# A two-layer decoder step on one core: score products issued one step earlier, and one gate's sigmoid taken out of the evictions

**Profile.** How to read it: one execution, slowest core, us unless ns; L and a number is a source line. 1 busy time by engine, 2 the same in 40 slices (tenths; PEclk the granted TensorE clock), 3 DMA queues, 4 the chain that set the end, 5 groups by cost and what they waited for, 6 DMA issues and landing times. The chain is left out here.

```text
span 3745.8 us, 63424 instructions
## 1 busy us (share of the span) xinstructions
PE 3319.5 (89%) x22223; PEld 3153.4 (84%) x22223; DVE 1423.2 (38%) x2135; ACT 1358.7 (36%) x2210; POOL 1547.2 (41%) x1036
## 2 busy tenths in 40 slices
PE   5978888863799869999999997999987999999998
PEld 5977877850788869999999996888875999999998
DVE  4044444321055554343333423235435443333332
ACT  2123333410145433443443432333433344443442
POOL 2432222224133322566666662322323266666664
PEclk8969998955799999999999998999998999999999
DMA  4444434332001112344444441110121144444444
GB/s 167 130 140 137 136 118 139 107 142 85 27 31 34 34 58 67 121 136 132 140 150 135 137 150 58 45 51 32 34 86 66 49 135 136 139 139 135 135 154 127
DMA packets 155761, 390.80 MB, mean 104 GB/s; under 512 B 22570, under 2 KB 73130, under 8 KB 153468
## 3 DMA queue, kind: packets, MB, share of 16 engines
q1 hardware_dynamic: 129436, 327.84, 27.4%
q0 software_dynamic: 14848, 36.20, 3.3%
q10 hardware_dynamic: 11296, 24.45, 1.8%
HBM read 361.25 MB, written 31.34 MB: 105 GB/s over the span
## 5 line engine op out<-in xcount | busy, mean ns | idle before, releaser
L516 POOL TENSOR_TENSOR back_WL<-back_RAW,back_WH 128x1024 fp32r<-128x1024 f32 (+1 forms) x408 | 956.4, 2351 | 689.4 <-ACT back_WH L628 688.5
L566 PE MATMUL PS<-back_TH,back_WH 128*128 128x344 f32 x2112 | 681.0, 322 | 18.9 <-DVE back_TL L737 18.9
L566 PE MATMUL PS<-back_TL,back_WH 128*128 128x344 f32 x2112 | 678.8, 321 | 0.0
L566 PE MATMUL PS<-back_TH,back_WL 128*128 128x344 f32 x2112 | 678.2, 321 | 0.0
L628 ACT ACTIVATE back_WH<-back_RAW 128x1024 fp32r<-128x1024 f32 (+1 forms) x408 | 421.6, 1034 | 526.7 <-DMA back_RAW<-in_w 393.2
L566 PEld LDWEIGHTS PS<-back_TH,back_WH 128*128 128x128 f32 x2112 | 401.3, 190 | 20.6 <-POOL back_WL L516 12.5
L566 PEld LDWEIGHTS PS<-back_TL,back_WH 128*128 128x128 f32 x2112 | 401.4, 190 | 0.0
L566 PEld LDWEIGHTS PS<-back_TH,back_WL 128*128 128x128 f32 x2112 | 401.2, 190 | 0.0
L782 DVE TENSOR_TENSOR back_HL<-back_TMP,back_HH 128x344 f32 x132 | 322.1, 2440 | 130.0 <-ACT back_HH L641 130.0
L1126 PE MATMUL PS<-layer_XH,layer_WH 128*128 128x344 f32 x960 | 335.0, 349 | 29.5 <-POOL layer_WL L1075 26.4
L566 PE MATMUL PS<-back_HH,back_WH 128*128 128x344 f32 x1056 | 338.4, 320 | 0.0
(11 more groups left out here) (394 smaller groups left out, 6005.5 us busy)
## 6 DMA issues: line engine op xcount, KB each, us to landing
back_RAW<-in_w SPq DMA_DIRECT2D x360, 512.0 KB, 3.4
cmp_PB<-in_cmp SPq DMA_DIRECT2D x256, 128.0 KB, 2.9
cmp_PB<-in_cmp POOLq DMA_DIRECT2D x256, 128.0 KB, 2.9
back_RAW<-in_w SPq DMA_DIRECT2D x48, 384.0 KB, 3.1
layer_WR<-in_w_even SPq DMA_DIRECT2D x54, 256.0 KB, 2.8
layer_WR<-in_w_odd SPq DMA_DIRECT2D x50, 256.0 KB, 2.9
XT<-in_xT SPq DMA_DIRECT2D x4, 1032.0 KB, 8.1
xl_aside<-XL ACTq DMA_DIRECT2D x1, 4128.0 KB, 13.3
```

The costliest lines, as they stand in the source:

```text
L516: pool.tensor_tensor(lo, raw, hi.bitcast(F32), ALU.subtract).then_inc(wl_ready, 1)
L566: mm = pe.matmul(m.PS[:, bank, 0:CH], wgt[:, t % RING, w], tok[:, k0 + k], start=(k0 + k + n == 0), stop=(last and n == 2 and k == kt - 1))
```

**Starting point.**

- time, median of 3 runs: 3741.2 us (3737.73 to 3749.95)
- the profiled execution: 3748.16 us, span 3745.8 us
- mean granted TensorE clock: 0.928 of full speed
- busy: TensorE, VectorE, ScalarE, GpSimd: 89%, 38%, 36%, 41%
- prompt attention: about 285 to 755 us of the span
- first linear attention: about 985 to 1410 us
- TensorE busy in four stretches of 100 us from 300 us: 85.9, 86.3, 88.0, 86.5 us
- TensorE busy in three stretches of 100 us from 1000 us: 90.2, 90.5, 90.6 us

**Task.**

```python
def masked_softmax(s, mask, axes):
    s = jnp.where(mask, s, NEG)
    m = jnp.max(s, axis=axes, keepdims=True)
    p = jnp.where(mask, jnp.exp(s - m), 0.0)
    return p / jnp.maximum(jnp.sum(p, axis=axes, keepdims=True), TINY)

# attention, one branch: q is a block of 128 tokens
ss = jnp.einsum('bqgrd,bkgd->bgrqk', qb, kv[:, :, 0]) * scale - slopes * dist
pp = masked_softmax(ss, mask, (-1,))
o = jnp.einsum('bgrqk,bkgd->bqgrd', pp, kv[:, :, 1])

# HGRN2: four heads of 128 keys and 128 values
q = jax.nn.silu(p[..., :hk])
f = lb + (1.0 - lb) * jax.nn.sigmoid(p[..., hk:2 * hk])
o, S = chunk_gla(q, 1.0 - f, i, jnp.log(f), s0)
o = rmsnorm(o, gain) * jax.nn.sigmoid(og)
```

**Patch.** In prompt attention TensorE computes the scores of step s+2 ahead of turning the probabilities of step s, where before it computed those of step s+1 there. In the first linear attention the forget gate's tile is evicted with a plain copy, and one sigmoid over the whole tile follows: for heads 1 to 3 at the end of the steps of the head before, for head 0 after its eviction. VectorE's `forget` waits for that pass.

```diff
-                    out = act.activation((kT if gla else fT)[:, cols], m.PS[:, (pos * 3 + c) % 2, 0:CH],
-                                         ACT.Copy if gla else ACT.Sigmoid)
+                    out = act.activation((kT if gla else fT)[:, cols], m.PS[:, (pos * 3 + c) % 2, 0:CH], ACT.Copy)
...
+            def open_gate(h):
+
+                evacuated(act, h, ORDER.index(1))
+                act.activation(fT, fT, ACT.Sigmoid).then_inc(sig_ready, 1)
...
                 act.activation(SSQ[:, 0:QT], SSQ[:, 0:QT], ACT.Sqrt, bias=EPS, scale=1.0 / V).then_inc(sq_ready, 1)
+                if more and not gla:
+                    open_gate(h + 1)
...
                 evac_then(0, pos, (0, pos + 1))
+                if pos == 0 and not gla:
+                    open_gate(0)
...
             def forget(h):
 
-                evacuated(dve, h, ORDER.index(1))
+                dve.wait_ge(sig_ready, h + 1 + ONE)
...
+                scores(1)
                 for s in range(NS):
-                    if s + 1 < NS:
-                        scores(s + 1)
+                    if s + 2 < NS:
+                        scores(s + 2)
                     turn_probs(s)
                     if s >= 1:
                         values(s - 1)
```

More of the change, by code:

```diff
@@ L1012, in linear_attention @@
         kf_ready = sem("kf_ready")
+        sig_ready = sem("sig_ready")
         lf_ready = sem("lf_ready")
```

**Estimate beforehand.** TensorE was taken to set the pace in both parts, losing time in short gaps. Gains of 21 us in attention and 5 us from the gate sum to 26 us: 3715 us predicted, between 3698 and 3733 us.

**Outcome.** New time over old: 0.9902, so faster.

The changed kernel takes 3710.89 us (median of 4 runs, 3707.05 to 3715.45) against 3745.57 us before in the same comparison: a ratio of 0.9902, with a 95% interval of 0.9886 to 0.9919, by which the kernel is 37 us faster (30 to 43); the two medians are 34.7 us apart. A second comparison gave 0.9889 (0.9862 to 0.9916). The profiled span is 3704.5 us (3745.8 before), the mean granted clock 0.929 (0.928).

What follows compares the result with a forecast made beforehand.

Steps and rivals of the forecast that it cites:

- 21 us from attention: Prompt attention: at most 35 us of gaps, less about 10 us for page transfers and 4 us for shortened gaps.
- 5 us from the gate: First linear attention: 9 us from three heads, less 4 us for the whole pass at the end of the steps.
- The mechanism in attention: Prompt attention: scores a step earlier remove the cause of 20.1 + 7.2 us and 8.0 us of TensorE gaps.
- The ceiling of 35 us: Prompt attention: 20.1 + 7.2 us of gaps ahead of turnings and 8.0 us ahead of page products, at most recoverable.
- The 14 us taken off: Prompt attention: about 10 us for waits passing to page transfers and 4 us for gaps that only get shorter.
- The 10 us for the page transfers: Between second and third page units, four rounds: the wait passes to the transfers, about 10 us taken off.
- 9 us less 4 us: First linear attention: three heads at an estimated 3 us each, less 4 us for the pass's table load and ScalarE time.
- The way to no gain: Page transfers bound over one interval in four and late sigmoid stalls samples: about 3735 us; chance of within 0.3%: 0.15.

**Why the prediction was right in direction and too small in size.**

The forecast was 3715 us, 26 us less than before: 21 us from attention and 5 us from the gate. Measured were 3710.9 us, 37 us less by the ratio of the runs (30 to 43). The main cause of the gain is the one named: VectorE could not score step s+2 until TensorE had made the values product of step s-1 and the scores behind it, so the exponential and the copies came late for the next turning of the probabilities. With the scores made a step earlier, the time in which TensorE's weight loads sat idle in the attention stage fell from 116.0 to 79.2 us, with the same work.

- **The mechanism in attention: right.** The gaps ahead of the turnings went from 31.9 to 1.4 us. With the attention part alone the stage took 491.3 us instead of 525.5 us, and the kernel 3708 us instead of 3745 us. With the scores placed behind the turning, but still ahead of the values product, the stage took 496.1 us: what counts is that the scores are ready before the values product. Their being on TensorE ahead of the turning adds some 5 us more, hardly above the 4 us by which two traces of the same code differ.
- **The ceiling of 35 us: the term that was mis-sized most.** The forecast added up three rows of gaps, 20.1 + 7.2 us ahead of the turnings and 8.0 us ahead of the products with the cache pages, and called that the most that could come back. But the stretch began at 300 us, when attention runs from 233 to 759 us (and not from 285 us, as the table of the profile before has it), which left out 3.4 us. It took the page products' gap from the row of TensorE's matmuls (8.0 us) and the other gaps from the rows of the weight loads; by the weight loads the gap ahead of the page products is 13.5 us. By one kind of row over the whole stage the gaps are 45.4 us, of which 8.0 us stay. Another gap, ahead of the values products that wait for the sampled group's SiLU (20.5 us), got 2.3 us shorter. That makes 39.7 us, near the 36.7 us of idle time that went. And with four page issues fewer on GpSimd the stage took 482.7 us, 42.8 us less than before, past the ceiling.
- **The 14 us taken off: too much.** Of the gaps named, 1.4 us are left ahead of the turnings, where 4 us were taken off, and 6.6 us ahead of the page products, where 10 us were. So of the 16 us by which the forecast for these gaps was short (37.4 us against 21 us), 10 us lie in the ceiling and 6 us in what was taken off.
- **The 10 us for the page transfers: the place right, the cause wrong.** The interval from the second to the third unit of pages (32 of them) in a round took 26.7 to 27.1 us before and, in three rounds of four, 26.8 to 27.1 us after: as forecast, the wait passed to the pages there, and nothing was gained. TensorE waited for pages for 5.9 us after the change and for 2.7 us before. But the forecast read it as transfers still moving bytes. With half the bytes in each transfer the wait was still 4.6 us; with 12 instead of 16 transfers issued by GpSimd it was gone, and the idle time of the stage 5.8 us shorter. GpSimd takes 14.4 us from the start of its first issue of a unit to the end of its last, starts them 2.3 us after the unit's last product, and a transfer takes some 2.8 us to land: 19.5 us of the 19.8 us between two units' products. In the fourth round its issues took 13.1 us, and the interval 25.5 us. The low DMA share (0.31) in the last 3 us before the products, on which the forecast rested, was the tail of that issuing: GpSimd's last issues ended at 568.0 us, and the products began at 570.9 us.
- **The gate: right, and near in size.** The forecast was 9 us less 4 us. With the gate part alone the kernel took 0.9981 of its time (0.9967 to 0.9995), 2 to 12 us less. The three heads whose evictions lost their table loads took 281.9 us instead of 290.6 us, but the last head 94.2 us instead of 90.9 us; over all traces the four heads took 6.3 us less with the new gate. TensorE's wait for the exponential, 7.3 us, was gone. The 4 us were taken off for a table load and a pass of 2.35 us at the end of each head's steps; 1.2 us of it came out of ScalarE's idle time there, and VectorE waited 1.1 us for the rest. Each table load lasted 1.28 us, and the next instruction began 1.29 us after the load's start with no gap in front. The Trainium skill (ScalarE: Activation LUTs, "What ACT_TABLE_LOAD costs") gives 1283 ns for the load, with which this trace agrees, and 1.38 us of drain for every switch, which does not show here: the load at 1078.06 us follows an instruction that ended at 1078.04 us.
- **The way to no gain** (transfers bounding more than one interval in four, and the late sigmoid stalling the samples, 3735 us) did not come. The pages held back one interval in each round. The sigmoid did hold back the update of the samples' states, but TensorE waited only 1.1 us for it (2.2 us with the whole change).

The two parts add up. With the new order of the scores the attention stage takes 489.9 to 491.3 us, with the old one 521.5 and 525.5 us, 33 us less on average; the four heads add 6 us. That is 39 us against 37 us (30 to 43) by the runs of the whole change.

**What to carry to other kernels.**

In a pipeline of several engines, ask which product an idle engine waits for, and what stands in front of that product on the engine that makes it; if the buffer is free, the product can be put a step earlier at no cost in work, and the gaps of the engine that sets the pace close behind it (here from 31.9 to 1.4 us). Add up a ceiling from one kind of row (weight loads, where they are the tightest stream) over the whole stage, from its first instruction on. Before a wait for a transfer is put down to bandwidth, compare the time from the first to the last issue with the time that there is. And before a few us of a stage are put down to a change, look at a stage that the change leaves alone: here such a stage differed by 4 us between two traces, most of it in busy time and not in waits.

**What the runs showed of the hardware that was not expected.**

**The small dynamic transfers from GpSimd were bound by their issue.** Transfers of 128 KB whose source page is loaded from a table were issued in fours: 0.54 us for one and about 1.65 us between two fours, 14.4 us from the first to the last of 16. In the last of the four rounds the time between two fours was 1.3 us. SyncE's 16 took 12.7 us in the same interval. With 64 KB each, the pace was the same, and the landing time fell from 2.8 to 2.2 us. The Trainium skill (Trainium Kernel Development and Optimization, "Key Constraints") says that issuing from several engines only saves the sequencer's issue time; here that issue time, with the loading of the page numbers between the issues, was just what set the wait.

**The low clock moves with the schedule.** The interval from the third to the fourth unit of a round took 29.3 us twice and 32.1 us twice before. These are its windows before and after (the two of each that differ most):

```profile
441.50:470.80 29.30, 25.94 (x268) 23.32 (x268) 10.96 (x46) 11.34 (x27) 8.61 (x16) 1.00 0.48 144
570.90:603.00 32.10, 28.65 (x268) 26.06 (x268) 10.96 (x46) 11.46 (x28) 8.60 (x16) 0.89 0.44 132
```

```profile
430.90:457.20 26.30, 24.93 (x266) 23.36 (x266) 10.87 (x46) 11.60 (x29) 8.60 (x16) 1.00 0.52 161
550.80:578.70 27.90, 26.53 (x266) 24.89 (x266) 11.05 (x46) 11.81 (x29) 8.59 (x16) 0.94 0.49 152
```

At full clock (2.4 GHz) the interval lost 3.0 us (29.3 to 26.3); a spell at 1.2 GHz inside it (a granted clock of 0.50 from 583 to 586 us before, and from 564 to 566 us after) added 2.8 us before and 1.6 us after. In both, TensorE had run the page products at full clock without a gap and then was idle for 0.8 to 0.9 us of the next 3 us; it was much the same ahead of the intervals that kept the full clock, so that this alone does not tell them apart. With fewer page issues all four of these intervals ran at full clock and took 26.35 us, while the mean clock of the stage was 0.91. What moves these spells was not tried.
